# Gate and up projections with the weights stationary and x moving, all but each stage's first column group

## The chip, the cores and the metric

The kernel runs on one core of one Trainium2 chip. The metric is the device time of one execution in microseconds (us). TensorE (PE in the profile) does the matmuls, ScalarE (ACT) and VectorE (DVE) move data out of the accumulator memory (PSUM) and prepare operands, GpSimd (POOL) does small work, and SyncE (SP) issues the weight loads. PEld in a view is PE's loading of a stationary operand.

## What is computed

A transformer of two layers on 256 tokens of width 1024, all in float32. Each layer has a gated feed-forward stage, an attention stage and a second feed-forward stage, so there are four feed-forward stages, ffn0 to ffn3. They alone are touched here:

```python
SEQ, D_MODEL, D_FF = 256, 1024, 2816

def swiglu(x, w_gate, w_up, w_down):
    return (jax.nn.silu(x @ w_gate) * (x @ w_up)) @ w_down

x = post_norm(x, 0.5 * swiglu(x, ffn1_w_gate[layer], ffn1_w_up[layer], ffn1_w_down[layer]), ...)
...
x = post_norm(x, 0.5 * swiglu(x, ffn2_w_gate[layer], ffn2_w_up[layer], ffn2_w_down[layer]), ...)
```

## The kernel before

**Precision.** Each float32 operand is split into a high and a low part in a reduced float type (`w_hi`, `w_lo` for weights, `xt_hi`, `xt_lo` for x turned so that its 1024 features lie on partitions). A product is three matmuls: high by high, high by low, low by high (lines 1448 to 1450).

**Weights.** They come as units of 1 MB (128 x 2048 values). Four slots of `raw` take the loads (line 439). ACT writes `w_hi` (line 664), DVE writes `w_lo` (line 962). A unit may be split once the unit four before it has been used (`unit_used`), and loaded once that one has been split (`lo_ready`). `unit_used` counts when PE has finished a unit.

**A feed-forward stage.** The 2816 hidden columns are cut into five groups of 512 and one half group of 256. A full group is four units: gate columns for features 0 to 511 and 512 to 1023, then up columns for the same. The half group is two units, each with 256 gate and 256 up columns side by side. That makes 22 units, n0 to n0 + 21; the down projection has 11 more. x is the stationary operand, 128 tokens by 128 features, and 512 weight columns move. So a group is passed over twice, once for each tile of 128 tokens (`tok`), with 12 matmuls of 512 columns for a unit and tile, 24 for a unit. The result has tokens on partitions: gate in bank `acc[2 * tok]`, up in `acc[2 * tok + 1]`. The PSUM has eight banks: four of `acc`, two of `trb`, two of `aux`; the last four are not written by these products.

**The way out of a group.** For each tile ACT takes Silu of the gate bank into `sil` (line 713, part of `y`), DVE multiplies it by 0.5 and the up bank into `h_nat` (line 1033, part of `y`; it frees the two banks with `acc_free`), and PE transposes `h_nat` in blocks of 128 x 128 (line 1498, called by `turn_h`), since the down projection needs h with hidden columns on partitions. A turn is four blocks into one bank of `trb`, or two for the half group. Then ACT copies the high part (line 717) and DVE the low part (line 1038) to `ht_hi` and `ht_lo`. The turns stand on PE's queue inside the pass of the next tile, ahead of its last unit:

```python
with pe.Fori(1 if stage == "ffn0" else 0, G_FULL - 1) as g:
    pe.wait_ge(acc_free, 2 * g + e0)
    ins = run_units(1, n0, range(4), columns_unit, between={3: lambda: turn_h(g, 0, 4)})
    finish(1, ins)
    pe.wait_ge(acc_free, 2 * g + (e0 + 1))
    ins = run_units(0, n0, range(4), columns_unit, ready=4 * g + (n0 + 5), between={3: lambda: turn_h(g, 1, 4)})
    finish(0, ins)
```

Every engine works through its own instruction list in the order written; semaphores are all that ties them. The order of the groups is 0 to 4, then the half group, then the down projection in three parts (units 0 to 2, 3 to 6, 7 to 10), each for tile 0 and then tile 1.

Of the kernel before, what the change touches and what calls it, by code (L numbers as in the profile page):

```python
# [18 lines left out]
F32 = mybir.dt.float32  # L19
# [7 lines left out]
P = 128  # L27
# [27 lines left out]
SLOTS = 4  # L55
# [85 lines left out]
def count_events():  # L141
# [8 lines left out]
    for stage in STAGES:  # L150
        groups = G_FULL + 2 if stage.startswith("ffn") else 2 if stage in ("nsa_in", "kv") else 1
        for g in range(groups):
            for tok in range(TOKS):
                fill[stage, g, tok] = e
                e += 1
# [7 lines left out]
    for stage in STAGES:  # L163
        if stage.startswith("ffn"):
            for g in range(G_FULL + 1):
                turn.extend([("h", stage, g, 0), ("h", stage, g, 1)])
# [38 lines left out]
def units_through(stage, g):  # L205

    if stage.startswith("ffn"):
        in_stage = min(4 * (g + 1), UNITS_GU) if g <= G_FULL else UNITS_FFN
    else:
        in_stage = 4 * (g + 1)  # L210
    return UNIT_OF[stage] + in_stage
# [3 lines left out]
N_UNITS = UNIT_OF["ffn3"] + UNITS_FFN  # L215

# [14 lines left out]
def build_program(nc, x_in, x_turned, const, squares_in, w_gate_up, w_downs, ln_g, ln_b, w_in, w_out_a,  # L231
                  cmp_pos, cmp_w1, cmp_b1, cmp_w2, w_kv, w_q, lambdas, subln_g, w_out_b, out):
    with ExitStack() as ctx:
# [12 lines left out]
        xt_hi = sb("xt_hi", [P, KT, SEQ], F32R)  # L246
        xt_lo = sb("xt_lo", [P, KT, SEQ], F32R)
# [85 lines left out]
        aux = ctx.enter_context(nc.psum_tensor("aux", [P, 2, 512], F32))  # L333
        score_bank = [acc[:, 0], acc[:, 1], aux[:, 0]]
# [26 lines left out]
        silu_done = sem("silu_done")  # L361
        tr_full = sem("tr_full")
# [66 lines left out]
        def _(sp):  # L429
# [11 lines left out]
            def load_ffn(stage):  # L441
# [9 lines left out]
                def group(g, peeled):  # L451
                    for j in range(4):
                        load(n0 + j, source(g, j), None if peeled else g * 4 + (n0 + j - SLOTS + 1))
# [26 lines left out]
                for half in range(2):  # L480
                    load(n0 + 4 * G_FULL + half, rows(w_gate_up[i], half * 512, 4, 2 * full, 512))
# [175 lines left out]
        def _(act):  # L657
# [50 lines left out]
            def ffn_stage(stage, pending):  # L708
                n0, e0, t0 = UNIT_OF[stage], FILL_OF[stage, 0, 0], TURN_OF["h", stage, 0, 0]
                pending()  # L710

                def silu(tok, c):
                    act.activation(sil[:, tok, 0:c], acc[:, 2 * tok, 0:c], ACT.Silu).then_inc(silu_done, 1)  # L713

                def h_high(t, bank, g, tok, k):
                    act.wait_ge(tr_full, t + 1)
                    act.activation(ht_hi[:, bass.ds(4 * g, k), tok * P:(tok + 1) * P],  # L717
                                   trb[:, bank, 0:k * P].rearrange("p (k c) -> p k c", c=P),
                                   ACT.Copy).then_inc(tr_hi, 1)

                if stage == "ffn0":
                    act.wait_ge(unit_used, n0 + 2)
                    act.wait_ge(masks_ready, 2)
                    silu(0, 512)
                    silu(1, 512)
                    split_units(n0 + 4, n0 + 8)
                    for tok in range(TOKS):
                        h_high(t0 + tok, (t0 + tok) % 2, 0, tok, 4)
                with act.Fori(1 if stage == "ffn0" else 0, G_FULL - 1) as g:
                    act.wait_ge(tile0_full, g + TILE0_FILLS[stage, 0])  # L730
                    silu(0, 512)
                    for j in range(4):
                        n = n0 + 4 + j
                        if j == 3:
                            act.wait_ge(unit_used, 4 * g + (n0 + 4))
                            silu(1, 512)
                        split_unit(n, n % SLOTS, g * 16 + 16 * (n // SLOTS + 1), g * 4 + (n - SLOTS + 1))
                    h_high(2 * g + t0, t0 % 2, g, 0, 4)
                    h_high(2 * g + (t0 + 1), (t0 + 1) % 2, g, 1, 4)
                for g in (G_FULL - 1, G_FULL):  # L740
                    c = 512 if g < G_FULL else HALF
                    filled(act, stage, g, 0)
                    silu(0, c)
                    n = n0 + 4 * (g + 1)
                    split_units(n, n + c // 128 - 1)
                    if g == G_FULL:
                        h_high(t0 + 2 * g, t0 % 2, g, 0, c // P)
                    filled(act, stage, g, 1)
                    silu(1, c)
                    split_units(n + c // 128 - 1, n + c // 128)  # L750
                    for tok in range(TOKS):
                        if tok or g < G_FULL:
                            h_high(t0 + 2 * g + tok, (t0 + tok) % 2, g, tok, c // P)

# [195 lines left out]
        def _(dve):  # L950
# [50 lines left out]
            def norm(stage, tok, meanwhile=None):  # L1001

                k = NORM_OF[stage]
                group = G_FULL + 1 if stage.startswith("ffn") else 0
# [19 lines left out]
            def ffn_stage(stage, pending):  # L1024
                n0, e0, s0 = UNIT_OF[stage], FILL_OF[stage, 0, 0], SPLIT_OF["h", stage, 0, 0]
                t0 = TURN_OF["h", stage, 0, 0]
                i0 = 2 * (G_FULL + 1) * int(stage[3])
                pending()

                def gated(i, tok, c):  # L1030
                    dve.wait_ge(silu_done, i + 1)
                    up = acc[:, 2 * tok + 1] if c == 512 else acc[:, 2 * tok, HALF:2 * HALF]
                    dve.scalar_tensor_tensor(h_nat[:, tok, 0:c], sil[:, tok, 0:c], 0.5, up, ALU.mult,  # L1033
                                             ALU.mult).then_inc(acc_free, 1)

                def h_low(s, bank, g, tok, k):
                    dve.wait_ge(tr_hi, s + 1)
                    dve.tensor_tensor(ht_lo[:, bass.ds(4 * g, k), tok * P:(tok + 1) * P],  # L1038
                                      trb[:, bank, 0:k * P].rearrange("p (k c) -> p k c", c=P),
                                      ht_hi[:, bass.ds(4 * g, k), tok * P:(tok + 1) * P].bitcast(F32),  # L1040
                                      ALU.subtract).then_inc(tr_free[bank], 1)

                if stage == "ffn0":
                    split_units(n0 + 4, n0 + 5)
                    filled(dve, stage, 0, 0)
                    gated(i0, 0, 512)
                    split_units(n0 + 5, n0 + 6)
                    filled(dve, stage, 0, 1)
                    gated(i0 + 1, 1, 512)
                    split_units(n0 + 6, n0 + 7)  # L1050
                    split_units(n0 + 7, n0 + 8)
                    for tok in range(TOKS):
                        h_low(s0 + tok, (t0 + tok) % 2, 0, tok, 4)
                with dve.Fori(1 if stage == "ffn0" else 0, G_FULL - 1) as g:
                    gated(2 * g + i0, 0, 512)
                    for j in range(4):
                        n = n0 + 4 + j
                        if j == 3:
                            gated(2 * g + (i0 + 1), 1, 512)
                        split_unit(n, n % SLOTS, 4 * g + (n + 1))  # L1060
                    h_low(2 * g + s0, t0 % 2, g, 0, 4)
                    h_low(2 * g + (s0 + 1), (t0 + 1) % 2, g, 1, 4)
                for g in (G_FULL - 1, G_FULL):
                    c = 512 if g < G_FULL else HALF
                    gated(i0 + 2 * g, 0, c)
                    n = n0 + 4 * (g + 1)
                    split_units(n, n + c // 128 - 1)
                    if g == G_FULL:
                        h_low(s0 + 2 * g, t0 % 2, g, 0, c // P)
                    gated(i0 + 2 * g + 1, 1, c)  # L1070
                    split_units(n + c // 128 - 1, n + c // 128)
                    for tok in range(TOKS):
                        if tok or g < G_FULL:
                            h_low(s0 + 2 * g + tok, (t0 + tok) % 2, g, tok, c // P)
# [11 lines left out]
            def last_norm():  # L1086

                tok, k, e = 1, NORM_OF["ffn3"], FILL_OF["ffn3", G_FULL + 1, 1]
# [8 lines left out]
                filled(dve, "ffn3", G_FULL + 1, tok)  # L1097
# [347 lines left out]
        def _(pe):  # L1445
# [92 lines left out]
            def first_groups(n0, e0, turn_h):  # L1538

                for j in range(4):  # L1540
# [3 lines left out]
                    for k, toks in ([(k, range(TOKS)) for k in range(4)] if j < 3 else  # L1544
# [14 lines left out]
                group(0, e0 + 2, n0 + 4, range(4), columns_unit,  # L1559
                      {1: lambda: turn_h(0, 0, 4), 3: lambda: turn_h(0, 1, 4)})  # L1560

            def ffn_stage(stage, turn_rest, operand, next_x):
                n0, e0, t0 = UNIT_OF[stage], FILL_OF[stage, 0, 0], TURN_OF["h", stage, 0, 0]

                def turn_h(g, tok, k):
                    pe.wait_ge(acc_free, 2 * g + (e0 + tok + 1))
                    turn_blocks(None, (t0 + tok) % 2, [h_nat[:, tok, j * P:(j + 1) * P] for j in range(k)],
                                g + (t0 + tok) // 2)


                if stage == "ffn0":
                    first_groups(n0, e0, turn_h)
# [4 lines left out]
                with pe.Fori(1 if stage == "ffn0" else 0, G_FULL - 1) as g:  # L1577
                    pe.wait_ge(acc_free, 2 * g + e0)
                    ins = run_units(1, n0, range(4), columns_unit,
                                    between={3: lambda: turn_h(g, 0, 4)})  # L1580
                    finish(1, ins)
# [490 lines left out]
```

## Time and profile before

| | |
|---|---|
| device time, median of 3 runs | 1027.33 us (1024.5 to 1029.98) |
| span of the profiled execution, first to last instruction | 1024.2 us |
| PE busy | 1008.7 us, 98% |
| DVE busy | 581.7 us, 57% |
| ACT busy | 480.3 us, 47% |
| mean granted TensorE clock | 0.997 of 2.4 GHz |

The profile is one execution. Its span is within the range of the three times and 3.1 us under their median. An instruction's duration runs from its start to its end; PE's matmuls overlap, so what a matmul costs in a stream is read from start to start, not from its duration. "Idle" of an instruction is the time for which its engine did nothing ahead of it, and the name behind the arrow is what ended that.

### The profile page before, as it was taken

To read this page: it belongs to the slowest core of one execution; us is meant where nothing else is said; L and a number is where in the kernel's file an instruction comes from. 1 tells how busy PE (TensorE), PEld (TensorE's weight loads), DVE (VectorE), ACT (ScalarE), POOL (GpSimd) and SP (SyncE) were. 2 spreads that over 40 slices of the span, in tenths; PEclk is the share of its full clock that TensorE was granted. 3 is DMA by queue.
4 is the path that set the end of the run, shared out by engine and by line. 5 is a ranking of instruction groups with operands and counts; after the bars stand their busy time and mean duration, and the time that the engine had idled before them with its cause. 6 is when DMAs were issued, how large, how long until landed. Compare 5 with 4: busy or idle time off the path is not lost.

```text
span 1024.2 us, 12688 instructions
## 1 busy us (share of the span) xinstructions
PE 1008.7 (98%) x4970; PEld 839.5 (82%) x4970; DVE 581.7 (57%) x585; ACT 480.3 (47%) x650; POOL 108.2 (11%) x141
## 2 busy tenths in 40 slices
PE   9999999999999999999999999999998999999997
PEld 7888888888788888888888888888887888888885
DVE  6655443765856654463575554563588774555444
ACT  7443442445673544452453434452467655554330
POOL 0010000223920100000022000000025110000000
PEclk9999999999999999999999999999999999999999
DMA  9676544650312755445447655455442364455431
GB/s 336 236 258 251 197 175 171 196 215 1 112 55 86 249 200 202 166 171 199 164 165 238 223 197 203 164 173 196 164 164 83 115 212 167 164 193 211 170 123 42
DMA packets 75836, 179.48 MB, mean 175 GB/s; under 512 B 3264, under 2 KB 5456, under 8 KB 75792
## 3 DMA queue, kind: packets, MB, share of 16 engines
q1 hardware_dynamic: 73312, 170.21, 47.5%
q0 software_dynamic: 2480, 8.66, 2.5%
q8 instruction: 31, 0.51, 0.2%
q14 instruction: 13, 0.11, 0.0%
HBM read 177.81 MB, written 1.05 MB: 175 GB/s over the span
## 4 chain that ended last, share of the span: by engine, by line
PE 94%; DVE 3%; ACT 2%; DMA 0%; issue 0%; POOL 0%; POOLq 0%; SPq 0%; DVEq 0%; ACTq 0%
PE acc L1448 27%; PE acc L1450 27%; PE acc L1449 27%; PE trb L1498 5%; PE acc L1685 2%; ACT norm_gb L775 1%; PE acc L1551 1%; PE acc L1554 1%; PE acc L1555 1%; PE acc L1821 1%; PE aux L1729 1%; DMA raw<-ffn_gate_up 0%; ACT y L795 0%; PE acc L1927 0%; DVE neg_max L1128 0%
## 5 line engine op out<-in xcount | busy, mean ns | idle before, releaser
L962 DVE TENSOR_TENSOR w_lo<-raw,w_hi 128x2048 fp32r<-128x2048 f32 x148 | 337.7, 2284 | 209.0 <-ACT w_hi L664 208.8
L664 ACT ACTIVATE w_hi<-raw 128x2048 fp32r<-128x2048 f32 x148 | 282.2, 1907 | 197.8 <-PE acc L1450 195.0
L1448 PE MATMUL acc<-w_hi,xt_hi 128*128 128x512 f32 x896 | 355.6, 397 | 0.2 <-DVE xt_lo L977 0.2
L1450 PE MATMUL acc<-w_hi,xt_lo 128*128 128x512 f32 x896 | 348.2, 389 | 0.0
L1449 PE MATMUL acc<-w_lo,xt_hi 128*128 128x512 f32 x896 | 347.6, 388 | 0.0
L1450 PEld LDWEIGHTS acc<-w_hi,xt_lo 128*128 128x128 f32 x896 | 168.1, 188 | 35.4
L1448 PEld LDWEIGHTS acc<-w_hi,xt_hi 128*128 128x128 f32 x896 | 168.4, 188 | 32.5 <-issue 1.1
L1449 PEld LDWEIGHTS acc<-w_lo,xt_hi 128*128 128x128 f32 x896 | 168.6, 188 | 31.5
L1448 PE MATMUL acc<-w_hi,ht_hi 128*128 128x512 f32 x352 | 137.4, 390 | 0.0
L1449 PE MATMUL acc<-w_lo,ht_hi 128*128 128x512 f32 x352 | 136.8, 389 | 0.0
L1450 PE MATMUL acc<-w_hi,ht_lo 128*128 128x512 f32 x352 | 136.8, 389 | 0.0
L547 POOL TENSOR_SCALAR rstd<-total 128x1 f32<-128x1 f32 x11 | 11.4, 1040 | 735.0 <-ACT aux L705 735.0
L1450 PEld LDWEIGHTS acc<-w_hi,ht_lo 128*128 128x128 f32 x352 | 66.1, 188 | 13.7
L1449 PEld LDWEIGHTS acc<-w_lo,ht_hi 128*128 128x128 f32 x352 | 66.1, 188 | 13.5
L1448 PEld LDWEIGHTS acc<-w_hi,ht_hi 128*128 128x128 f32 x352 | 66.1, 188 | 13.5
L717 ACT ACTIVATE ht_hi<-trb 128x512 f32 (+2 forms) x48 | 26.7, 556 | 106.8 <-PE trb L1498 106.8
L1038 DVE TENSOR_TENSOR ht_lo<-trb,ht_hi 128x512 f32 (+2 forms) x48 | 30.5, 642 | 70.9 <-ACT ht_hi L717 70.9
L713 ACT ACTIVATE y<-acc 128x512 f32<-128x512 f32 (+1 forms) x48 | 26.9, 563 | 70.0 <-PE acc L1450 69.7
L1033 DVE SCALAR_TENSOR_TENSOR y<-y,acc 128x512 f32<-128x512 f32 (+1 forms) x48 | 30.7, 639 | 39.6 <-ACT y L713 39.6
L705 ACT ACTIVATE aux<-y,total 128x1024 f32<-128x1024 f32 x11 | 12.3, 1120 | 53.8 <-DVE total L1014 53.8
L676 ACT ACTIVATE xt_hi<-trb 128x512 fp32r<-128x512 f32 x24 | 13.2, 596 | 40.5 <-PE trb L1498 40.5
L1498 PEld LDWEIGHTS trb<-id_r,y 128*128 128x128 f32 x200 | 24.9, 139 | 7.5 <-DVE y L993 0.6
(216 smaller groups left out, 811.2 us busy)
## 6 DMA issues: line engine op xcount, KB each, us to landing
raw<-ffn_gate_up SPq DMA_DIRECT2D x84, 1024.0 KB, 5.3
raw<-ffn_w_down SPq DMA_DIRECT2D x44, 1024.0 KB, 4.8
raw<-w_kv SPq DMA_DIRECT2D x8, 1024.0 KB, 5.1
raw<-w_in SPq DMA_DIRECT2D x6, 1024.0 KB, 5.7
raw<-ffn_gate_up SPq DMA_DIRECT2D x16, 256.0 KB, 6.3
raw<-w_out_a SPq DMA_DIRECT2D x4, 1024.0 KB, 4.8
raw<-w_q SPq DMA_DIRECT2D x4, 1024.0 KB, 5.0
raw<-w_out_b SPq DMA_DIRECT2D x4, 1024.0 KB, 5.4
```

What stands on the lines that cost most here:

```text
L664: act.activation(w_hi[:, slot, 0:k * c], raw[:, slot, 0:k * c], ACT.Copy).then_inc(hi_ready, 1)
L676: act.activation(dst, turned, ACT.Copy).then_inc(tr_hi, 1)
L713: act.activation(sil[:, tok, 0:c], acc[:, 2 * tok, 0:c], ACT.Silu).then_inc(silu_done, 1)
L717: act.activation(ht_hi[:, bass.ds(4 * g, k), tok * P:(tok + 1) * P], trb[:, bank, 0:k * P].rearrange("p (k c) -> p k c", c=P), ACT.Copy).t ...
L962: dve.tensor_tensor(w_lo[:, slot, 0:k * c], raw[:, slot, 0:k * c], w_hi[:, slot, 0:k * c].bitcast(F32), ALU.subtract).then_inc(lo_ready, 1)
L1033: dve.scalar_tensor_tensor(h_nat[:, tok, 0:c], sil[:, tok, 0:c], 0.5, up, ALU.mult, ALU.mult).then_inc(acc_free, 1)
L1038: dve.tensor_tensor(ht_lo[:, bass.ds(4 * g, k), tok * P:(tok + 1) * P], trb[:, bank, 0:k * P].rearrange("p (k c) -> p k c", c=P), ht_hi[:, ...
L1448: pe.matmul(out_ap, s_hi, hi, start=first, stop=False)
L1449: pe.matmul(out_ap, s_hi, lo, start=False, stop=False)
L1450: return pe.matmul(out_ap, s_lo, hi, start=False, stop=last)
L1498: ins = pe.transpose(trb[:, bank, j * P:(j + 1) * P], b, ident)
L1685: ins = pe.matmul(acc[:, 2 + m, (h % per_turn) * width:(h % per_turn + 1) * width], turned_probs[:, j % 2, k * P:(k + 1) * P], v_of(h, m, ...
```

## The change

For the four full groups 1 to 4 and the half group the roles are swapped: the stationary operand is a block of 128 x 128 weights, and x moves, with all 256 tokens at once. `xt` now holds high and low part in one tile, so that one matmul of 512 columns multiplies a block of `w_hi` by the 256 tokens of `xt_hi` and the 256 of `xt_lo`; they land in the low and the high half of one bank. A second matmul of 256 columns adds the block of `w_lo` by `xt_hi` to the low half. The two halves of a bank have to be added: ACT copies the half that holds the products of `xt_lo` (columns 256 to 511, the one of the low parts) to SBUF, DVE adds the half at columns 0 to 255 (the one of the high parts). The result already has hidden columns on partitions, so nothing is transposed. A unit is passed over once. Gate sums of a full group go to `trb` and `acc[0:2]`, up sums to `aux` and `acc[2:4]`. The first group keeps the old form and its two turns. The half group moves ahead of groups 1 to 4, on SP's queue, on ACT, DVE and PE; its gate sums go to `aux`, its up sums to `acc[0:2]`.

```diff
@@ sync @@
+                for half in range(2):
+                    load(n0 + 4 + half, rows(w_gate_up[i], half * 512, 4, 2 * full, 512))
                 with sp.Fori(1, G_FULL) as g:
                     group(g, False)
...
-                for half in range(2):
-                    load(n0 + 4 * G_FULL + half, rows(w_gate_up[i], half * 512, 4, 2 * full, 512))
@@ PSUM @@
+        half_gate, half_up = [aux[:]], [acc[:, 0:2]]
+        full_gate, full_up = [trb[:], acc[:, 0:2]], [aux[:], acc[:, 2:4]]
@@ scalar @@
+                def low_sums(to, pairs, done):
+                    for part, banks in enumerate(pairs):
+                        act.activation(to[:, part].rearrange("p (b s) -> p b s", s=SEQ), banks[:, :, SEQ:2 * SEQ],
+                                       ACT.Copy).then_inc(done, 1)
+                def wide_silus(pairs, used, count):
+                    act.wait_ge(unit_used, used)
+                    low_sums(sil, pairs, gate_low)
+                    for part in range(len(pairs)):
+                        act.wait_ge(gate_summed, count + part)
+                        act.activation(sil[:, part], sil[:, part], ACT.Silu).then_inc(wide_silu, 1)
+                def wide_high(pairs, used, count, kt):
+                    act.wait_ge(unit_used, used)
+                    low_sums(h_nat, pairs, up_low)
+                    for part in range(len(pairs)):
+                        act.wait_ge(wide_gated, count + part)
+                        act.activation(ht_hi[:, bass.ds(kt + 2 * part, 2), :],
+                                       h_nat[:, part].rearrange("p (k s) -> p k s", s=SEQ), ACT.Copy).then_inc(wide_hi, 1)
...
+                split_units(n0 + 8, n0 + 9)
+                wide_silus(half_gate, n0 + 6, s0 + 1)
+                wide_high(half_up, n0 + 6, s0 + 1, 4 * G_FULL)
+                split_units(n0 + 9, n0 + 10)
+                with act.Fori(1, G_FULL) as g:
                     for j in range(4):
+                        n = n0 + 6 + j
+                        if j == 1:
+                            wide_silus(full_gate, 4 * g + (n0 + 4), 2 * g + s0)
                         if j == 3:
+                            wide_high(full_up, 4 * g + (n0 + 6), 2 * g + s0, 4 * g)
                         split_unit(n, n % SLOTS, g * 16 + 16 * (n // SLOTS + 1), g * 4 + (n - SLOTS + 1))
@@ vector @@
+                def summed(to, pairs, copied, count, done):
+                    for part, banks in enumerate(pairs):
+                        both = to[:, part].rearrange("p (b s) -> p b s", s=SEQ)
+                        dve.wait_ge(copied, count + part)
+                        dve.tensor_tensor(both, both, banks[:, :, 0:SEQ], ALU.add).then_inc(done, 1)
...
+                wide_gates(half_gate, s0 + 1)
+                wide_products(half_up, s0 + 1)
+                wide_low(1, s0 + 1, 4 * G_FULL)
@@ tensor @@
+            def wide_unit(n, half, banks):
+                hi, lo = weights(w_hi, n), weights(w_lo, n)
+                for b, bank in enumerate(banks):
+                    cols = slice(b * P, (b + 1) * P)
+                    for k in range(4):
+                        kt = 4 * half + k
+                        pe.matmul(bank.rearrange("p (a s) -> p a s", a=2), hi[:, k, cols], xt[:, :, kt, :],
+                                  start=(kt == 0), stop=False)
+                        ins = pe.matmul(bank[:, 0:SEQ], lo[:, k, cols], xt_hi[:, kt, :], start=False, stop=(kt == KT - 1))
+                ins.then_inc(unit_used, 1)
...
+                for half in range(2):
+                    if half == 1:
+                        if stage == "ffn0":
+                            turn_h(0)
+                        turn_h(1)
+                    pe.wait_ge(lo_ready, n0 + 4 + half + 1)
+                    wide_unit(n0 + 4 + half, half, [aux[:, 0], aux[:, 1], acc[:, 0], acc[:, 1]])
+                for tok in range(TOKS):
+                    copied("h", stage, tok)
+                with pe.Fori(1, G_FULL) as g:
+                    for j in range(4):
+                        n = n0 + 2 + j
+                        if j == 0:
+                            pe.wait_ge(up_summed, s0 + 1)
+                            pe.wait_ge(gate_summed, 2 * g + (s0 - 1))
+                        if j == 2:
+                            pe.wait_ge(up_summed, 2 * g + (s0 - 1))
+                        pe.wait_ge(lo_ready, 4 * g + (n + 1))
+                        wide_unit(n, j % 2, [bank[:, b] for bank in (full_gate, full_up)[j // 2] for b in range(2)])
```

`wide_gates` and `wide_products` on DVE call `summed` for the gate and the up banks; `wide_products` then multiplies Silu, 0.5 and up as before, and `wide_low` writes `ht_lo`.

On PE, in the loop over full groups of ffn0 before, around a turn (`id_r` is the identity, `y` holds `h_nat`):

```order
L1566 REGISTER_ALU
L1498 MATMUL trb<-id_r,y 128x128 [waits tr_free0,acc_free]
L1498 MATMUL trb<-id_r,y 128x128 x3
L1448 MATMUL acc<-w_hi,xt_hi 128x512
L1449 MATMUL acc<-w_lo,xt_hi 128x512
L1450 MATMUL acc<-w_hi,xt_lo 128x512
```

On PE now, in ffn0, where the half group ends and the loop over groups 1 to 4 begins:

```order
L1579 MATMUL acc<-xt,w_hi 128x512
L1581 MATMUL acc<-xt,w_lo 128x256
L1630 UNCONDITIONAL_BRANCH [waits tr_free1,tr_free0]
L1635 ISA [waits up_summed]
L1638 ISA [waits gate_summed]
L1579 MATMUL trb<-xt,w_hi 128x512 [waits lo_ready]
L1581 MATMUL trb<-xt,w_lo 128x256
```

The transposes and the triples of 512 columns are gone from the loop; pairs of 512 and 256 columns stand there, and ahead of the loop's first pair PE waits for the sums of the half group.

On ACT before, in the loop of ffn0, from the Silu of tile 1 on:

```order
L713 ACTIVATE y<-acc 128x512 [waits unit_used]
L664 ACTIVATE w_hi<-raw 128x2048 [waits unit_used,raw_in3]
L716 ISA
L717 ISA [waits tr_full]
L717 ACTIVATE ht_hi<-trb 128x4x128
```

On ACT now, at the half group of ffn1 (the splits of units n0 + 8 and n0 + 9 stand around it):

```order
L677 ACTIVATE w_hi<-raw 128x2048 [waits unit_used,raw_in1]
L730 ACTIVATE y<-aux 128x512 [waits unit_used]
L738 ACTIVATE y<-y 128x512 [waits gate_summed]
L730 ACTIVATE y<-acc 128x512 [waits unit_used]
L745 ACTIVATE ht_hi<-y 128x512 [waits wide_gated]
L677 ACTIVATE w_hi<-raw 128x2048 [waits unit_used,raw_in2]
```

On DVE now, at the same place:

```order
L982 TENSOR_TENSOR w_lo<-raw,w_hi 128x2048 [waits hi_ready]
L1057 TENSOR_TENSOR y<-y,aux 128x512 [waits gate_low]
L1057 TENSOR_TENSOR y<-y,acc 128x512 [waits up_low]
L1067 SCALAR_TENSOR_TENSOR y<-y 128x512 [waits up_summed,wide_silu]
L1073 TENSOR_TENSOR ht_lo<-y,ht_hi 128x512 [waits wide_hi]
L982 TENSOR_TENSOR w_lo<-raw,w_hi 128x2048 [waits hi_ready]
```

Where Silu and one copy from `trb` stood, ACT now has a copy from `aux`, a Silu that waits for DVE's sum, and only then the copy of the up sums, for which DVE's second sum waits.

## Rows read from the trace of the kernel before

**Rows 1.** The page: span, and busy time by engine.

```profile
span 1024.2 us, 12688 instructions
...
PE 1008.7 (98%) x4970; PEld 839.5 (82%) x4970; DVE 581.7 (57%) x585; ACT 480.3 (47%) x650; POOL 108.2 (11%) x141
```

**Rows 2.** Stretches: length, busy time by engine (count), granted clock, DMA share, GB/s.

```profile
268.30:270.50 2.20, 0.07 (x1) 0.00 (x0) 2.10 (x5) 0.00 (x0) 1.89 (x3) 1.00 0.01 4
271.00:274.40 3.40, 3.40 (x17) 3.05 (x14) 0.64 (x2) 2.90 (x10) 3.32 (x4) 0.50 0.90 295
364.30:387.00 22.70, 22.70 (x106) 18.80 (x105) 11.74 (x8) 11.14 (x10) 0.00 (x0) 1.00 0.54 182
```

**Rows 3.** Timeline of PE, last down units of ffn3: start, duration, instruction.

```profile
997.58 0.39 PE L1448 MATMUL acc<-w_hi,ht_hi 128*128 128x512 f32 x1
...
1015.03 0.39 PE L1450 MATMUL acc<-w_hi,ht_lo 128*128 128x512 f32 x1
1015.26 0.28 PE L1448 MATMUL acc<-w_hi,ht_hi 128*128 128x256 f32 x1
...
1016.57 0.28 PE L1450 MATMUL aux<-w_hi,ht_lo 128*128 128x256 f32 x1
```

**Rows 4.** Timeline of PE around turns of ffn1.

```profile
374.28 0.60 PE L1498 MATMUL trb<-id_r,y 128*128 128x128 f32 x4
...
385.62 0.60 PE L1498 MATMUL trb<-id_r,y 128*128 128x128 f32 x4
385.98 0.48 PE L1448 MATMUL acc<-w_hi,xt_hi 128*128 128x512 f32 x1
386.29 0.40 PE L1449 MATMUL acc<-w_lo,xt_hi 128*128 128x512 f32 x1
...
454.25 0.38 PE L1498 MATMUL trb<-id_r,y 128*128 128x128 f32 x2
454.39 0.48 PE L1448 MATMUL acc<-w_hi,xt_hi 128*128 128x512 f32 x1
```

**Rows 5.** Groups by line and shape: count, busy us, mean ns, idle before.

```profile
L1498 PE MATMUL trb<-id_r,y 128*128 128x128 f32 x200 | 30.6, 272 | 0.4 <-DVE y L993 0.4
...
L713 ACT ACTIVATE y<-acc 128x512 f32<-128x512 f32 x40 | 23.8, 598 | 58.5 <-PE acc L1450 58.2
L681 ACT ACTIVATE y<-trb 128x512 f32<-128x512 f32 x24 | 14.6, 609 | 5.6 <-PE trb L1498 5.6
...
L1038 DVE TENSOR_TENSOR ht_lo<-trb,ht_hi 128x512 f32 x30 | 20.6, 688 | 61.8 <-ACT ht_hi L717 61.8
```

**Rows 6.** Timeline of all engines where one engine's end starts another's work.

```profile
334.55 0.15 DVE L1014 TENSOR_SCALAR total<-total 128x1 f32<-128x1 f32 x1
...
334.74 1.12 ACT L705 ACTIVATE aux<-y,total 128x1024 f32<-128x1024 f32 x1 [1.15 <-DVE total L1014]
...
354.54 0.39 PE L1450 MATMUL acc<-w_hi,xt_lo 128*128 128x512 f32 x1
...
354.97 0.60 ACT L713 ACTIVATE y<-acc 128x512 f32<-128x512 f32 x1 [1.29 <-PE acc L1450]
...
355.46 1.91 ACT L664 ACTIVATE w_hi<-raw 128x2048 fp32r<-128x2048 f32 x1
...
389.03 0.60 ACT L713 ACTIVATE y<-acc 128x512 f32<-128x512 f32 x1 [0.78 <-PE acc L1450]
...
389.66 0.69 DVE L1033 SCALAR_TENSOR_TENSOR y<-y,acc 128x512 f32<-128x512 f32 x1 [1.87 <-ACT y L713]
...
815.42 0.69 DVE L1414 TENSOR_TENSOR k_nat<-acc,rms 128x512 f32<-128x512 f32 x1 [1.15 <-POOL rms L645]
...
816.17 1.09 PE L1498 MATMUL trb<-id_r,k_nat 128*128 128x128 f32 x8 [0.58 <-DVE k_nat L1414]
```

**Rows 7.** The page: the two splits of a weight unit.

```profile
L962 DVE TENSOR_TENSOR w_lo<-raw,w_hi 128x2048 fp32r<-128x2048 f32 x148 | 337.7, 2284 | 209.0 <-ACT w_hi L664 208.8
L664 ACT ACTIVATE w_hi<-raw 128x2048 fp32r<-128x2048 f32 x148 | 282.2, 1907 | 197.8 <-PE acc L1450 195.0
```

More of the change, by code:

```diff
@@ L150, in count_events @@
     for stage in STAGES:
-        groups = G_FULL + 2 if stage.startswith("ffn") else 2 if stage in ("nsa_in", "kv") else 1
-        for g in range(groups):
+        groups = ("first", "down") if stage.startswith("ffn") else range(2) if stage in ("nsa_in", "kv") else range(1)
+        for g in groups:
             for tok in range(TOKS):
@@ L164, in count_events @@
         if stage.startswith("ffn"):
-            for g in range(G_FULL + 1):
-                turn.extend([("h", stage, g, 0), ("h", stage, g, 1)])
+            pair("h", stage)
         if stage == "nsa_in":
@@ L207, in units_through @@
     if stage.startswith("ffn"):
-        in_stage = min(4 * (g + 1), UNITS_GU) if g <= G_FULL else UNITS_FFN
+        in_stage = 4 if g == "first" else UNITS_FFN
     else:
@@ L723, in ffn_stage @@
                     act.wait_ge(masks_ready, 2)
-                    silu(0, 512)
-                    silu(1, 512)
+                    silu(0)
+                    silu(1)
                     split_units(n0 + 4, n0 + 8)
[L727 to L731, printed above, removed]
+                else:
+                    filled(act, stage, "first", 0)
+                    silu(0)
+                    split_units(n0 + 4, n0 + 7)
+                    filled(act, stage, "first", 1)
+                    silu(1)
+                    split_units(n0 + 7, n0 + 8)
@@ L1003, in norm @@
                 k = NORM_OF[stage]
-                group = G_FULL + 1 if stage.startswith("ffn") else 0
+                group = "down" if stage.startswith("ffn") else 0
                 e = FILL_OF[stage, group, tok]
@@ L1054, in ffn_stage @@
-                with dve.Fori(1 if stage == "ffn0" else 0, G_FULL - 1) as g:
-                    gated(2 * g + i0, 0, 512)
+                    filled(dve, stage, "first", 1)
+                    gated(1)
+                    split_units(n0 + 6, n0 + 8)
+                else:
+                    gated(0)
+                    split_units(n0 + 4, n0 + 7)
+                    gated(1)
+                    split_units(n0 + 7, n0 + 8)
+                for tok in range(TOKS):
+                    at = slice(0, 4), slice(tok * P, (tok + 1) * P)
+                    low_part(("h", stage, tok), ht_hi[:, at[0], at[1]], ht_lo[:, at[0], at[1]])
@@ L1576, in ffn_stage @@
                         copied(*operand, 1, part)
[L1577 to L1581, printed above, removed]
-                    pe.wait_ge(acc_free, 2 * g + (e0 + 1))
-                    ins = run_units(0, n0, range(4), columns_unit, ready=4 * g + (n0 + 5),
-                                    between={3: lambda: turn_h(g, 1, 4)})
-                    finish(0, ins)
```

156 lines of the change are left out of this document (62 added, 94 removed).

## The prediction

> **What bounds the kernel now.** I read the page first: PE is busy for 1008.7 of 1024.2 us, the next engine for 581.7 [rows 1]. A busy PE is not yet a full one, so the second look is at one round of the loop in ffn1, 22.70 us from one turn to the one after next: PE busy for all of it at a granted clock of 1.00, DVE for 11.74 us, ACT for 11.14 us, the DMA engines for 0.54 of the time [rows 2]. Nothing makes PE wait there; the other engines and the loads run in its shadow. So in these stages time is the number of PE's instructions, each at its distance from start to start. The third look gives these distances. From 997.58 to 1015.26 us stand 78 matmuls of 512 columns: 17.68 / 78 = 0.2267 us each. Then come 12 of 256 columns; eleven steps in 1.31 us make 0.119 us each [rows 3]. 512 and 256 columns at 2.4 GHz would be 0.213 and 0.107 us, so about 0.013 us comes on top of each instruction, whatever its size.
>
> **Transposes removed.** Two turns of four blocks are 11.34 us apart (374.28 to 385.62) with 48 matmuls between [rows 4]; 48 x 0.2267 = 10.88, which leaves 0.46 us for a turn. It shows in two pieces: 0.36 us to the next matmul (385.62 to 385.98), and a step of 0.31 in place of 0.23 behind that. A turn of two blocks takes 0.14 us (454.25 to 454.39) and the same 0.08 behind: 0.22. The change drops in each stage eight turns of four (groups 1 to 4, two tiles) and two of two; the first group's two stay. 8 x 0.46 + 2 x 0.22 = 4.1 us a stage, **16.5 us** in four. All of it was on PE's path, since PE never waits there. Note that the mean duration of such a transpose, 272 ns [rows 5], is not its cost; four of them overlap.
>
> **Matmuls changed.** A unit had 24 matmuls of 512 columns: 24 x 0.2267 = 5.441 us. It gets 16 of 512 and 16 of 256: 16 x (0.2267 + 0.119) = 5.531 us. The columns are the same (12,288), the instructions eight more. The trace has no stream in which the two sizes alternate. From below a pair is bounded by the 256 columns alone, 0.107, if their fixed part hid under the long matmul; from above by two rows as they stand. I take the rows, since the part on top is the same in both sizes. 18 units in 4 stages are 72: 72 x 0.090 = **+6.6 us** (from below -7.7).
>
> The Trainium skill, page "TensorE: Matmul & The Clock Gate", section "Back-to-back issue gap", gives an isolated warm gap of columns / 2.4 GHz plus 2.5 ns. This trace does not agree: 226.7 ns for 512 columns against 215.8. By the page's price the 576 added instructions would cost an estimated 1.4 us, and the sum below would be 5 us lower.
>
> **Waits added.** In the loop over groups 1 to 4 the eight banks are shared so that gate sums are drained while the two up units run, and up sums while the next two gate units run, 11 us each. The drain of a pair of banks is two copies on ACT, two additions on DVE and what follows, some 5 us, and ACT and DVE have eight such steps in a round in place of four: 2.4 and 2.8 us more (0.60 and 0.69 each [rows 5]), in a round in which each was idle for 11 [rows 2]. I cost that at nothing; the cover is those idle halves, and were it gone, PE would stand at the loop's waits.
>
> The half group has no such cover. Its last unit finishes gate and up sums at one time, and the up sums lie in `acc[0:2]`, which group 1 needs for its gate sums at once. PE's wait for `up_summed` stands ahead of the loop's first matmul, and all of PE's work is behind it. What must end first is a chain in which ACT and DVE take turns: copy of the gate half, addition, Silu, copy of the up half, addition. The Silu is in it because it stands ahead of the second copy on ACT. Step by step: a matmul of 256 columns ends 0.28 us after its start [rows 3]; PE's end to ACT 0.04 (354.93 to 354.97) [rows 6]; copy 0.61 [rows 5]; to DVE 0.03; addition 0.69; to ACT 0.04; Silu 0.49 until the next instruction starts (354.97 to 355.46); copy 0.61; to DVE 0.03; addition 0.69; DVE to PE 0.06 (816.11 to 816.17) [rows 5, 6]. That is 3.57 us from the last matmul's start. It would cost 0.12 anyway; the first matmul behind a break costs 0.08 more [rows 4]. So 3.5 us, four times: **+14.1 us**. Both engines should be free at that moment: the last split ahead of the chain can start when the half group's first unit is done, 0.46 + 5.53 = 6.0 us earlier (a turn and a unit). On ACT it stands behind the copy of that turn, done some 1.1 us in (0.46 for the turn, 0.6 for the copy), and it takes 1.91 on ACT and then 2.28 on DVE [rows 7]: 5.3 in all. That leaves about 0.7 us in hand.
>
> **The clock.** In attention, PE stood still from 268.30 to 270.50, all but 0.07 us, and right behind it the granted clock is 0.50 for 3.40 us (271.00 to 274.40), which is 1.2 of 2.4 GHz [rows 2]. A dense stream loses half of such a stretch, 1.7 us. The new waits are longer than that break, so each may bring the fall; but here dense work stands on both sides, and I cannot tell from one case. Bounds: none, 0; all four, 6.8. I take three of four, nearer to the row: **+5.1 us**.
>
> **What costs nothing.** The half group's two loads move ahead of groups 1 to 4 on SP's queue: the same bytes, and a unit is now wanted every 5.5 us in place of four in one pass of 11 us, with DMA at 0.54 [rows 2]. On ACT and DVE the half group's steps come earlier too; splits that wait behind them, of unit n0 + 9, are needed three units (16 us) later. In the down projection two turns are gone (counted above); the last group's sums must be out of `acc[0:2]` at its start, 11 us after they were complete, and out of `acc[2:4]` after the first part's tile 0, 8 us after they were. The first group, attention, down projection and norms keep their instructions.
>
> **Sum.** -16.5 + 6.6 + 14.1 + 5.1 = +9.3 us. Against the profiled execution that is 1024.2 + 9.3 = 1033.5 us of span. The median of the runs is 3.1 us above that span, so I state 1027.3 + 9.3 = **1036.6 us**. A measurement of this kernel can tell about 0.5% (5.1 us) from no change.
>
> **Rivals.**
> (a) The clock stays up. Then the sum is +4.2: 1031.5 us. For it: only PE's own break matters, and 3.5 us is short against the dense stretches. Against it: the 2.2 us break of [rows 2] sufficed.
> (b) Not slower: the fixed part of the 256-column matmul hides under the 512-column one. A pair costs 0.2267 + 0.107 = 0.333, a unit 5.334, so the passes gain 7.7 us in place of losing 6.6, and the sum is -5.0: 1022.3 us. It decides from a pair of 0.338 us down, where the sum is zero. Against it: 0.013 on top is in both rows of [rows 3], also where only small ones follow each other.
> (c) The chain starts late, because the split of unit n0 + 8 on DVE (2.28 us) is still in its way: the 0.7 us in hand was worked out from rows of another order. With the whole split, 4 x 2.3 more: 1045.7 us.
> (d) The wait does not stay at the loop's start but comes back in each round, because the longer drain with a split on either engine's queue ahead of it needs over 11 us. One us late in 16 rounds: 1052.6 us. Against it: the idle halves of [rows 2].
>
> **How the numbers follow.** Forecast 0.60, (a) 0.20, (b) 0.06, (c) 0.10, (d) 0.04. The forecast with two to four falls and the scatter of the runs spans 1032 to 1041. The range of 8 in 10 takes in (a) and the forecast with some of (c): 1029 to 1043; (b) and most of (c) and (d) are left out. Faster by over 0.5% (below 1022.2): half of (b) and a little, 0.04. Slower by over 0.5% (above 1032.5): nearly all of the forecast, a third of (a), (c) and (d), 0.78. Within: 0.18.
>
> **What the profile after would show.** PE idle four times for about 3.5 us, ended by DVE's addition from `acc`, ahead of the first matmul into `trb` of each stage. Pairs of 512 and 256 columns 0.346 us apart and rounds of 4 x 5.53 = 22.1 us in place of 22.7. Eight transposes of `y` a stage in place of 44. A clock of 0.50 for 3.4 us behind three of the waits, and a mean near 0.99. I am wrong if the waits are under 2.5 us, if pairs are under 0.338 us or over 0.36, or if PE waits inside the rounds.

## The result and the profile after

The changed kernel takes 1041.39 us (median of 4 runs, 1038.79 to 1044.92) against 1025.95 us for the kernel before in the same comparison: a ratio of 1.0154 (95% interval 1.0133 to 1.0176). It is slower by 15.4 us where 9.3 were forecast, inside the range given. The profiled execution has a span of 1039.1 us, 14.9 more than before. The page's head (beside [rows 1]):

```profile
span 1039.1 us, 13660 instructions
...
PE 1009.8 (97%) x5402; PEld 859.6 (83%) x5402; DVE 625.9 (60%) x649; ACT 510.7 (49%) x708; POOL 108.2 (10%) x141
```

PE has 432 matmuls more: 576 added, 144 transposes gone. Its busy time grew by 1.1 us, the span by 14.9, so 13.8 us of the added time is PE standing still; within the busy time, what the added matmuls and a lower clock cost and what the transposes save nearly cancel. First the standing still. Timeline of all engines in ffn1, from the last matmul of the half group to the first of group 1 (start, duration, instruction, idle before):

```profile
370.68 0.28 PE L1581 MATMUL acc<-xt,w_lo 128*128 128x256 f32 x1
371.00 0.60 ACT L730 ACTIVATE y<-aux 128x512 f32<-128x512 f32 x1 [3.25 <-PE acc L1581]
371.63 0.69 DVE L1057 TENSOR_TENSOR y<-y,aux 128x512 f32<-128x512 f32 x1 [1.55 <-ACT y L730]
372.35 0.63 ACT L738 ACTIVATE y<-y 128x512 f32<-128x512 f32 x1 [0.75 <-DVE y L1057]
372.89 0.58 ACT L730 ACTIVATE y<-acc 128x512 f32<-128x512 f32 x1
373.50 0.69 DVE L1057 TENSOR_TENSOR y<-y,acc 128x512 f32<-128x512 f32 x1 [1.18 <-ACT y L730]
...
374.41 0.79 PE L1579 MATMUL trb<-xt,w_hi 128*128 128x512 f32 x1 [3.45 <-DVE y L1057]
...
375.00 0.41 PE L1581 MATMUL trb<-xt,w_lo 128*128 128x256 f32 x1
```

This is the chain that was built from [rows 5, 6], in its order: 3.73 us from the last matmul's start to the next one's, where 3.57 were worked out. Most of the difference is the last step, from DVE's addition to PE, 0.22 us (374.19 to 374.41) in place of 0.06; the Silu took 0.05 more, and every other step is within 0.03. DVE was free when ACT's first copy ended. The group of these matmuls (count, busy us, mean ns, idle before) shows the four stages together, and that PE waits at no other place of the pass:

```profile
L1579 PE MATMUL acc<-xt,w_hi 128*128 128x512 f32 x576 | 204.7, 395 | 0.0
...
L1579 PE MATMUL aux<-xt,w_hi 128*128 128x512 f32 x320 | 113.8, 395 | 0.0
L1579 PE MATMUL trb<-xt,w_hi 128*128 128x512 f32 x256 | 97.3, 416 | 13.8 <-DVE y L1057 13.8
```

Second the clock. In the timeline above the first matmul takes 0.59 us to the next, and the one after it 0.43 (375.21 to 375.64), instead of 0.23. Stretches behind the four waits (length, busy by engine, granted clock, DMA share, GB/s):

```profile
42.80:49.60 6.80, 5.43 (x17) 4.67 (x18) 4.36 (x4) 2.84 (x3) 0.00 (x0) 0.51 0.28 107
373.90:377.20 3.30, 2.79 (x9) 2.41 (x10) 1.67 (x3) 2.19 (x2) 0.00 (x0) 0.52 0.23 89
609.40:612.80 3.40, 3.40 (x12) 2.86 (x13) 1.60 (x3) 2.43 (x2) 0.00 (x0) 0.52 0.05 19
882.50:885.80 3.30, 3.30 (x13) 2.77 (x12) 2.19 (x2) 1.72 (x1) 0.00 (x0) 0.52 0.00 0
```

The clock fell to its lower level (1.2 of 2.4 GHz) behind all four, and in ffn0 for twice as long as elsewhere. PE was at work in 14.92 us of these stretches; at full clock that work needs about half, so 7.5 us were lost. The first unit of each loop shows the same from start to start: 8.22, 7.11, 7.21 and 7.24 us, where the later units of the same stages take 5.55, 5.65, 5.55 and 5.55.

Third the pass itself. One round of the loop (groups of four units) in ffn1 and one in ffn2:

```profile
421.10:443.71 22.61, 22.61 (x130) 19.60 (x129) 14.16 (x12) 12.06 (x12) 0.00 (x0) 1.00 0.55 192
...
655.28:677.46 22.18, 22.18 (x130) 19.56 (x129) 14.16 (x12) 11.99 (x12) 0.00 (x0) 1.00 0.55 197
```

PE is busy throughout at full clock in both, with the same instructions, and yet one round is 0.43 us longer. All rounds of ffn1 have the longer form, all of ffn0, ffn2 and ffn3 the shorter: 5.65 or 5.55 us a unit. Before, a round was 22.70 with two turns in it [rows 2].

Three terms are read here: 54 units x (5.547 - 5.441) + 18 x (5.653 - 5.441) = +9.5; waits 4 x (3.73 - 0.12) = +14.4; clock +7.5. The transposes that are gone can't be read in this trace; with the prediction's -16.5 for them the sum is +14.9, the difference between the spans.

### The profile page after: what moved, and what is told of

The parts are those of the page before. It is cut to its first block, busy times and chain, and to the rows that moved or that the text cites. A ratio compares the mean times of both kernels' runs of the same rounds, so it can differ in the third digit from the quotient of the medians.

```text
span 1039.1 us, 13660 instructions
## 1 busy us (share of the span) xinstructions
PE 1009.8 (97%) x5402; PEld 859.6 (83%) x5402; DVE 625.9 (60%) x649; ACT 510.7 (49%) x708; POOL 108.2 (10%) x141
## 4 chain that ended last, share of the span: by engine, by line
PE 92%; DVE 3%; ACT 3%; issue 1%; DMA 1%; POOL 0%; SPq 0%; POOLq 0%; DVEq 0%; ACTq 0%
PE acc L1481 14%; PE acc L1483 14%; PE acc L1482 14%; PE acc L1579 13%; PE aux L1579 7%; PE acc L1581 7%; PE trb L1579 6%; PE trb L1531 4%; PE aux L1581 4%; PE trb L1581 3%; PE acc L1726 2%; ACT norm_gb L795 1%; PE acc L1597 1%; PE acc L1600 1%; PE acc L1601 1%; PE aux L1770 1%
## 5 line engine op out<-in xcount | busy, mean ns | idle before, releaser
L1579 PE MATMUL acc<-xt,w_hi 128*128 128x512 f32 x576 | 204.7, 395 | 0.0
L1581 PE MATMUL acc<-xt,w_lo 128*128 128x256 f32 x576 | 161.2, 280 | 0.0
L1579 PEld LDWEIGHTS acc<-xt,w_hi 128*128 128x128 f32 x576 | 108.4, 188 | 25.2
L1481 PE MATMUL acc<-w_hi,xt 128*128 128x512 f32 (+1 forms) x320 | 127.3, 398 | 0.2 <-DVE xt L997 0.2
L1483 PE MATMUL acc<-w_hi,xt 128*128 128x512 f32 (+1 forms) x320 | 123.5, 386 | 0.0
L1482 PE MATMUL acc<-w_lo,xt 128*128 128x512 f32 (+1 forms) x320 | 123.4, 386 | 0.0
L1579 PE MATMUL aux<-xt,w_hi 128*128 128x512 f32 x320 | 113.8, 395 | 0.0
L1579 PE MATMUL trb<-xt,w_hi 128*128 128x512 f32 x256 | 97.3, 416 | 13.8 <-DVE y L1057 13.8
L1581 PEld LDWEIGHTS acc<-xt,w_lo 128*128 128x128 f32 x576 | 109.0, 189 | 0.0
L1581 PE MATMUL aux<-xt,w_lo 128*128 128x256 f32 x320 | 89.5, 280 | 0.0
L1581 PE MATMUL trb<-xt,w_lo 128*128 128x256 f32 x256 | 74.6, 291 | 0.0
```

Source lines behind the costliest of these rows:

```text
L1481: pe.matmul(out_ap, s_hi, hi, start=first, stop=False)
L1482: pe.matmul(out_ap, s_hi, lo, start=False, stop=False)
L1483: return pe.matmul(out_ap, s_lo, hi, start=False, stop=last)
L1579: pe.matmul(bank.rearrange("p (a s) -> p a s", a=2), hi[:, k, cols], xt[:, :, kt, :], start=(kt == 0), stop=False)
L1581: ins = pe.matmul(bank[:, 0:SEQ], lo[:, k, cols], xt_hi[:, kt, :], start=False, stop=(kt == KT - 1))
```

## The experiments

Every time below is a median with its ratio to the kernel before, measured beside it (1024.9 to 1026.4 us).

**The wait moved into the unit.** Theory: the waits and the falls of the clock that they bring are the loss. Rival: the pass itself is. Group 1's first unit needs the half group's banks only for its third and fourth bank. The edit waits there; the wait for the gate sums of the round before, which guarded `trb`, stands one unit earlier (`ahead` is what the unit calls before its third bank):

```diff
-                        if j == 0:
-                            pe.wait_ge(up_summed, s0 + 1)
-                            pe.wait_ge(gate_summed, 2 * g + (s0 - 1))
+                        if j == 3:
+                            pe.wait_ge(gate_summed, 2 * g + s0)
...
+                        def second_pair():
+                            pe.wait_ge(up_summed, s0 + 1)
+                            pe.wait_ge(gate_summed, 2 * g + (s0 - 1))
...
+                                  second_pair if j == 0 else None)
...
+                    if b == 2 and ahead:
+                        ahead()
```

> The changed kernel, with PE's wait for the half group's up sums moved from the head of the loop over groups 1 to 4 to the middle of its first unit, ahead of the two banks that need it: two banks of `trb` (8 pairs, 2.8 us) are filled first. Theory (waits and clock): of each 3.6 us wait some 0.85 us is left, four times 2.75 us saved, and a wait that short doesn't bring the clock down, which saves the 7.5 us that the four falls cost: 1041.4 - 11 - 7.5 = 1023 us. Rival (the pass itself, with alternating sizes and both halves of x moving, is what costs): the time stays above 1035 us.

Measured 1026.07 us, ratio 0.9996 (0.998 to 1.0012): 15 us less than the change, level with the kernel before, where 1023 was expected. PE's wait in ffn1, and a round there:

```profile
370.54 0.49 PE L1581 MATMUL acc<-xt,w_hi 128*128 128x512 f32 x1 [0.54 <-DVE y L1057]
```

```profile
413.03:435.64 22.61, 22.61 (x130) 19.62 (x129) 14.15 (x12) 12.05 (x12) 0.00 (x0) 1.00 0.56 192
```

The wait shrank as expected and no clock fell behind it, in none of the four stages. All four stages have rounds of 22.6 us here, 3 stages x 18 units x 0.106 = 5.7 us more than in the profile of the change. The two profiled spans, 1039.1 and 1025.6 us, are 13.5 us apart, and the terms make 13.4: idle time 4 x (3.45 - 0.54) = 11.6, the clock 7.5, less these 5.7. The theory holds; the rival holds for that small part.

**Both copies ahead of the Silu as well.**

```diff
-                wide_silus(half_gate, n0 + 6, s0 + 1)
-                wide_high(half_up, n0 + 6, s0 + 1, 4 * G_FULL)
+                act.wait_ge(unit_used, n0 + 6)
+                low_sums(sil, half_gate, gate_low)
+                low_sums(h_nat, half_up, up_low)
+                act.wait_ge(gate_summed, s0 + 1)
+                act.activation(sil[:, 0], sil[:, 0], ACT.Silu).then_inc(wide_silu, 1)
...
```

> As the run with the wait in the middle of the unit, and on ACT both copies of the half group's sums stand ahead of the Silu. Theory: the chain to the up sums is 0.32 + 0.49 + 0.61 + 0.03 + 0.69 + 0.06 = 2.2 us and lies inside the 2.8 us of the two banks filled first; PE doesn't wait at all, no fall of the clock, 1019 us, which is under the kernel before (1026) by what the transposes saved less the added instructions. Rival (the pass costs more than the transposes saved, without any wait): above 1026 us.

Measured 1021.63 us, ratio 0.9955 (0.9937 to 0.9973): faster than the kernel before by some 0.5%. PE no longer waits at the half group. One round of each stage:

```profile
62.38:84.56 22.18, 22.18 (x130) 19.56 (x129) 14.17 (x12) 11.98 (x12) 0.00 (x0) 1.00 0.60 212
385.20:407.81 22.61, 22.61 (x131) 19.62 (x129) 14.15 (x12) 12.07 (x12) 0.00 (x0) 1.00 0.56 187
614.94:637.55 22.61, 22.61 (x130) 19.60 (x129) 14.15 (x12) 12.06 (x12) 0.00 (x0) 1.00 0.54 184
883.26:905.87 22.61, 22.61 (x130) 19.62 (x129) 14.16 (x12) 12.07 (x12) 0.00 (x0) 1.00 0.54 184
```

Three stages run at the slower pace, which the 1019 us expected did not reckon with; the single runs spread from 1017.99 to 1025.77. So the pass with weights stationary is worth having, once nothing waits for the half group.

**The order on ACT alone**, with PE's wait left at the head of the loop.

> The changed kernel with the order on ACT alone changed: both copies of the half group's sums ahead of the Silu; PE's wait stays at the head of the loop. Theory: PE's idle time falls from 3.6 to some 2.2 us, four times 1.4 us saved: 1036 us if the clock still falls each time, 1028 us if a break of 2.2 us between dense stretches leaves it up. Rival (the length of the chain doesn't set the wait): 1041 us and waits of 3.6 us.

Measured 1032.87 us, ratio 1.0057 (1.0034 to 1.0079). PE's wait in ffn1, and the stretch behind it:

```profile
370.78 0.49 PE L1585 MATMUL trb<-xt,w_hi 128*128 128x512 f32 x1 [2.18 <-DVE y L1063]
```

```profile
371.70:375.10 3.40, 3.40 (x13) 2.87 (x12) 1.94 (x2) 2.12 (x2) 0.00 (x0) 0.53 0.18 67
```

The chain's length sets the wait: without the Silu in it 2.18 us are left. Behind a break of 2.18 us between dense stretches the clock still fell to half, in this execution in all four stages; the 0.54 us of the first experiment did it in none.

It does not do so every time. The time lies between the 1036 us expected with the falls and the 1028 without. The profiled execution took 1034.88 us at a mean granted clock of 0.991, with a fifth fall in attention; the other three took 1033.76, 1031.97 and 1030.17 us at 0.994, 0.997 and 0.995. A fall of 3.4 us at half clock takes 0.0017 off the mean, so by this estimate the execution at 0.997 had one or two of the five falls at most.

**PE kept at work while it waits.** 14 matmuls into the free bank of `trb`, overwritten by the group that follows, ahead of the wait:

```diff
+                for _ in range(14):
+                    pe.matmul(trb[:, 0].rearrange("p (a s) -> p a s", a=2), xt_hi[:, 0, 0:P], xt[:, :, 0, :], start=True,
+                              stop=True)
                 with pe.Fori(1, G_FULL) as g:
```

> The changed kernel, with 14 matmuls of 512 columns into a free bank ahead of the wait (14 x 0.227 = 3.2 us, their result is overwritten), so that PE works while it waits; the chain it waits for is untouched. Theory (the falls of the clock are an own term of 7.5 us, brought by PE's break): granted clock 1.00 behind all four waits, and 1041.4 - 7.5 = 1034 us. Rival (the clock falls for another reason, or its cost is hidden): 1041 us, or more by what the added matmuls take.

Measured 1034.96 us, ratio 1.0088 (1.0054 to 1.0122). The wait of ffn1 and the stretch around and behind it:

```profile
369.31 0.28 PE L1581 MATMUL acc<-xt,w_lo 128*128 128x256 f32 x1
369.43 3.34 PE L1631 MATMUL trb<-xt 128*128 128x512 f32 x14
373.05 0.49 PE L1579 MATMUL trb<-xt,w_hi 128*128 128x512 f32 x1 [0.28 <-DVE y L1057]
```

```profile
370.00:376.00 6.00, 5.72 (x30) 4.54 (x29) 2.76 (x4) 3.69 (x5) 0.00 (x0) 1.00 0.54 174
```

The real work starts again 3.74 us after the half group's last matmul (369.31 to 373.05), as without the added ones, but at a clock of 1.00, in all four stages. So the falls are a term of their own, caused by PE standing still, and worth 6.4 us by the medians; 7.5 was read from the trace. The profiled spans differ by 5.8 us with one stage more at the slower pace here (18 units x 0.106 = 1.9), which makes 7.7.

**The price of an added instruction.** In the kernel before, the middle product of the gate and up passes in two halves:

```diff
-                pe.matmul(out_ap, s_hi, lo, start=False, stop=False)
+                for c in (slice(0, 256), slice(256, 512)):
+                    pe.matmul(out_ap[:, c], s_hi, lo[:, c], start=False, stop=False)
```

> The kernel before, with the middle one of each three matmuls (high x by low weights, 512 columns) in two of 256 columns, in all gate and up passes but the first of each stage: 624 instructions more, no column more, same output. It measures the price of an added instruction by itself. Theory (0.013 us for each, read from the rows of 512 and 256 columns): +8 us, 1034 us. Rival (the fixed part of a small matmul hides beside large ones): 1026 us.

Measured 1034.63 us, ratio 1.0098 (1.0074 to 1.0123): 10 us (7.6 to 12.6) for 608 instructions, 0.012 to 0.021 us each. (The expectation counted 624; in ffn0 three passes, not one, keep the whole product, and the trace has 1216 halves.) The fixed part does not hide here, and the pairs of the change, at 0.3466 us and over, are above the 0.338 from which rival (b) of the prediction would decide: it falls.

**The price of a transpose.** In the kernel before, each block of h turned twice.

> The kernel before, with each block of h transposed twice into the same place: 176 transposes more. It measures their price. Theory (0.11 us from start to start): +20 us, 1046 us, hence 16.5 us for the 144 that the change drops. Rival (each costs its mean duration of 0.272 us): +48 us, 1074 us.

Measured 1044.61 us, ratio 1.0184 (1.0165 to 1.0203), 18.9 us for 176. PE around a doubled turn of ffn1 (line 1569 is the added one):

```profile
391.22 0.60 PE L1569 MATMUL trb<-id_r,y 128*128 128x128 f32 x4
391.65 0.60 PE L1498 MATMUL trb<-id_r,y 128*128 128x128 f32 x4
392.01 0.48 PE L1448 MATMUL acc<-w_hi,xt_hi 128*128 128x512 f32 x1
```

Four more blocks add 0.43 us, 0.107 each, against a mean duration of 0.272. The Trainium skill, page "TensorE: Matmul & The Clock Gate", section "Part 4: PE-mode transpose", gives some 275 ns for a 128x128 one of bf16 in one kernel's context; the trace, with blocks of float32, agrees with that as a duration (272 ns), and the run shows that less than half of it is the price in a row of four.

**The two paces of the pass.** The traces so far hold 20 feed-forward stages in the new form (five kernels): 9 at 0.3466 us a pair, 11 at 0.3534. All rounds of a stage have one pace, and stages of one program can differ. Two runs test whether strict alternation keeps the slower pace up. In the first each bank gets its four matmuls of 512 columns, then its four of 256; in the second the whole unit gets 16 and then 16:

```diff
                     for k in range(4):
                         kt = 4 * half + k
                         pe.matmul(bank.rearrange("p (a s) -> p a s", a=2), hi[:, k, cols], xt[:, :, kt, :],
                                   start=(kt == 0), stop=False)
+                    for k in range(4):
+                        kt = 4 * half + k
                         ins = pe.matmul(bank[:, 0:SEQ], lo[:, k, cols], xt_hi[:, kt, :], start=False, stop=(kt == KT - 1))
```

> The changed kernel with the wait in the middle of the unit and both copies first, and in each bank the four matmuls of 512 columns ahead of the four of 256, in place of alternating. The traces so far show a pair of the alternating stream at 0.3466 or at 0.3534 us, for a whole stage at a time; the slower pace stood in three of four stages of that kernel (1021.6 us). Theory (the slower pace is a state that only the strict alternation keeps up; runs of long matmuls end it): 72 units at 5.55 us in all stages, some 5 us less, 1017 us. Rival (the pace is set by something outside the order of the matmuls, such as the weights' place): stages at 0.3534 a pair as before, 1021 us.

> As the run with the long matmuls first in each bank, but first for the whole unit: 16 of 512 columns over four banks, then 16 of 256. Theory (the slower pace needs the alternation): 5.55 us a unit or a little less in all stages. The cover of the wait shrinks from 2.8 to 8 x 0.227 = 1.8 us, so some 0.4 us of the 2.2 us chain shows in each stage: 1018 us. Rival (pace set outside the order): 1023 us.

Measured 1020.36 us, ratio 0.9951 (0.9937 to 0.9966), and 1017.57 us, ratio 0.9922 (0.9904 to 0.994). Both have one pace in all four stages, the first 5.61 us a unit, the second 5.57. One round of ffn1 in each:

```profile
389.11:411.56 22.45, 22.45 (x130) 19.62 (x129) 14.15 (x12) 12.00 (x13) 0.00 (x0) 1.00 0.55 186
```

```profile
389.12:411.39 22.27, 22.27 (x130) 19.69 (x129) 14.14 (x12) 11.98 (x13) 0.00 (x0) 1.00 0.55 187
```

The second's wait, in ffn1, is near the 0.4 us expected:

```profile
365.94 2.00 PE L1587 MATMUL trb<-xt,w_hi 128*128 128x512 f32 x8
368.19 1.19 PE L1587 MATMUL acc<-xt,w_hi 128*128 128x512 f32 x4 [0.25 <-DVE y L1063]
```

The first differs from the run with both copies ahead of the Silu in PE's order alone, so the weights lie where they lay there, and the two paces are gone: they go with the alternating order. The 1017 us expected of the first was too low, since what came is a third pace between the two: a unit takes 5.61 us with four in a row against 5.55 at the better pace, some 4.7 us more over 72 units.

**Both together.** Each half of a unit, two banks, in 8 long and then 8 short matmuls, so that the cover of the wait is 2.8 us again.

> The changed kernel with both copies first and the wait in the middle of the unit, where each half of a unit (two banks) is 8 matmuls of 512 columns and then 8 of 256. Theory: the cover of the wait is 2.8 us again, so PE doesn't wait at the half group at all (the run with 16 long ones first still waited 0.25 us), and the long ones in a row keep the even pace of some 5.58 us a unit: 1017 us, no fall of the clock behind a feed-forward stage's start. Rival (eight in a row are too few to leave the slower pace): units of 5.65 us in some stages, 1021 us.

Measured 1018.63 us (1016.75 to 1021.83), ratio 0.9938 (0.9917 to 0.9958). One round of each stage:

```profile
62.44:84.78 22.34, 22.34 (x130) 19.66 (x129) 14.18 (x12) 11.98 (x12) 0.00 (x0) 1.00 0.61 214
386.89:409.24 22.35, 22.35 (x130) 19.67 (x129) 14.15 (x12) 11.99 (x12) 0.00 (x0) 1.00 0.57 189
615.39:637.74 22.35, 22.35 (x130) 19.67 (x129) 14.15 (x12) 11.98 (x12) 0.00 (x0) 1.00 0.56 189
882.55:904.89 22.34, 22.34 (x130) 19.66 (x129) 14.16 (x12) 11.99 (x12) 0.00 (x0) 1.00 0.56 187
```

One pace, and no wait at the half group. It cannot be told apart from the run with 16 long ones first; both beat the kernel before by 0.6 to 0.8% and the change by about 2.2%.

## Why the prediction was right, point by point

**PE as the bound, and nothing hidden.** Right. ACT and DVE got some 30 and 44 us more work, and PE waits for them nowhere but at the place named; rivals (c) and (d) did not come.

**Transposes, -16.5.** Right within what the runs show. The doubled ones cost 0.107 each, 144 x 0.107 = 15.4. The other 1.1 us, what a turn costs beyond its blocks, is not measured by that run, which adds blocks and no turn; the balance of the profiles leaves 16.5 for both.

**Matmuls, +6.6.** The mechanism was right, the size was off: +9.5 in the profile. The step that failed is the price of a pair, taken as the sum of two rows, 0.346. It is 0.3466 at best, and 0.3534 in a second pace; no row of the kernel before has such pairs, so none could show it.

**Waits, +14.1.** Right: 14.4, with the five steps of the chain in the order given; the step from DVE to PE was 0.16 us longer than its row. The experiment on ACT's order shows that the Silu's place in the chain was real: 2.18 us without it, 3.45 with it.

**The clock, +5.1.** The term was undersized: 7.5. Four falls came where three were taken, and one lasted twice as long. The upper bound of 6.8 was built on one fall's length, and the longer one went past it. Rival (a), in which the clock stays up, is refuted by the run that kept PE at work: it took the falls away, and 6.4 us with them.

Together the misses of the two terms (+2.9 and +2.4) and of the waits (+0.3) make the 5.6 us between +9.3 and +14.9. They add up and do not cancel. Two things brought the stated time nearer to the measured one than the sum was. The base of 1027.3 was the median of three runs, and it is 1025.95 in the comparison: from there the forecast is 1035.2 and 6.1 us short. And 1041.39 lies at the upper end of what the forecast alone was given, 1032 to 1041; the room above it, up to 1043, was left for rival (c), which did not come.

**The signs of being wrong.** None came: waits of 3.45 us, pairs of 0.3466 and 0.3534 us, no wait of PE inside the rounds.

## What to carry to other kernels

When one tile's result must be drained before the bound engine can go on, write down the chain of drain steps link by link: here the one place without double buffering cost 14.4 us, and 21.9 with the clock that fell behind it, where the transposes saved 16.5. Look whether the first part of the next work can do without the bank in question, and put the wait there; and take from the chain on an in-order engine what its end does not need. A break of the bound engine may be charged twice, once for itself and once for the clock behind it; whether the second charge comes can differ from one execution to the next, so one profile does not settle it.

## What was not expected of the hardware

The clock behind a break of PE is not the same every time. Breaks of 0.5 us between dense stretches brought no fall (none of four), breaks of 3.5 us brought one each time in the profile of the change, for 3.3 to 3.4 us three times and for 6.8 us once. Breaks of 2.2 us brought one four times of four in the profile of the run on ACT's order, and by their mean clocks less often in its other executions. Attention has a break of 2.2 us in all eleven profiles, and its code is the same in all the kernels [rows 2]. Behind it the granted clock stood at half for 3.4 us in seven of them, for 6.8 us in two (the runs with 4 and with 16 long matmuls first), and did not fall in two (the run with both copies first and the wait in the unit, and the one with halved products). The break and what follows in the run with both copies first, then what follows in the run with 16 long ones first:

```profile
266.30:268.50 2.20, 0.12 (x1) 0.15 (x2) 2.13 (x4) 0.00 (x0) 1.89 (x3) 1.00 0.00 0
268.60:272.00 3.40, 3.40 (x31) 3.13 (x30) 1.83 (x5) 3.14 (x11) 3.25 (x4) 1.00 0.93 292
```

```profile
269.20:276.00 6.80, 6.80 (x33) 6.12 (x31) 2.71 (x7) 4.51 (x15) 6.56 (x7) 0.55 0.51 158
```

So the length of the break alone sets neither whether the clock falls nor for how long, and a difference of 1.7 or 3.4 us between single executions (half of a fall) can be this fall alone.

A stream of alternating 512- and 256-column matmuls, each with its own weight load, has two paces, 0.3466 and 0.3534 us a pair. Where the long ones stand 4, 8 or 16 in a row the pace was the same in all stages seen (12 of 12), 0.351, 0.349 and 0.348 us for a long and a short one, between the two. What makes a stream take the one or the other was not settled, but it is not chance alone: the half group's second unit has the faster pace in ffn0, where two turns stand ahead of it, and the slower one in the other stages, where one does, in all five kernels. Where nothing broke the stream behind it (the run with both copies first) the loop kept that pace. Behind the breaks of 0.5 us all four loops had the slower one, behind the added matmuls two of four. Of the eight loops that began with a fall of the clock six ended up at the faster one; in ffn0 of the run on ACT's order pairs 0.35 and 0.36 us apart stood ahead of the fall, and pairs of 0.3466 us behind it, without PE standing still between. No run sets the pace.
